# Attention steps: diagonals and the output's high part on ScalarE, VectorE's sums between the maxima, two products with V in a row

### Which function is being tuned?

```python
def gqa_dense(q, k, v):
    bsz, lq = q.shape[:2]
    qg = q.reshape(bsz, lq, N_KV_HEADS, Q_PER_KV, HEAD_DIM)
    s = jnp.einsum("bqkrd,bskd->bkrqs", qg, k, preferred_element_type=jnp.float32) * ATTN_SCALE
    p = jax.nn.softmax(s, axis=-1).astype(v.dtype)
    o = jnp.einsum("bkrqs,bskd->bqkrd", p, v)
    return o.reshape(bsz, lq, ATTN_WIDTH)
...
    o_l = blocked_attention(q_l, jnp.concatenate([k_l, k_c], axis=1), jnp.concatenate([v_l, v_c], axis=1))
...
    y_a = o_attn * jax.nn.silu(g_attn)
    y_s = rms_norm(y_ssd * jax.nn.silu(z), ssd_norm_g)
    return jnp.concatenate([y_a, y_s], axis=-1) @ w_out
```

### What does the change do?

ScalarE writes the shift diagonals, one activation with a per-partition scale for each of four heads, in place of one VectorE multiplication; ScalarE also copies the output's high part. The chunks of maxima are issued after score tiles 3, 7, 11, 15 and 17 instead of 1, 5, 9, 13 and 17, and the products with V of two pairs follow each other in steps that have maxima. VectorE's sums, reciprocal and low part get other places between the chunks.

```diff
@@ -1987,14 +1987,15 @@
     GROUPS_ALL = OWN_TILES * N_KV
     CHUNKS = [(512 * x, min(512, TOK - 512 * x)) for x in range(-(-TOK // 512))]
     N_CH = Q_PER_KV // 2 * len(CHUNKS)
-    MAX_AT = (1, 5, 9, 13, 17)
+    MAX_AT = (3, 7, 11, 15, 17)
     SHIFT_ROW, ODD = HEAD_DIM, HEAD_DIM
-    FOLD_AT, SHIFT_AT = 9, 13
+    PAIRS_AT = {3: (1, 3), 7: (5, 7), 11: (9, 11), 15: (13, 15), 17: (17,)}
+    FOLD_AT, DIAG_AT, SHIFT_AT, FIRST_SHIFT_AT, HIGH_AT = 9, 5, 13, 11, 16
     HI_SLOTS, LO_SLOTS, Q_SLOTS = 3, 2, 4
     PAIRS, SLOTS, LAG = TILES // 2, 4, 4
     POOL_PAIRS, DVE_PAIRS = (0, 1, 2, 5, 6, 8), (3, 4, 7)
     POOL_ADDS, DVE_ADDS = len(POOL_PAIRS) - 1, 3
-    LATE_SUMS, PAIR_SUMS, OUTPUTS = (3, 3), (5, 9), (7, 9, 9)
+    LATE_SUMS, PAIR_SUMS, RECIP_AT, LOW_AT = (1, 1), (3, 7), 5, 9
     with ExitStack() as ctx:
         def sb(name, shape, dt=F32):
             return ctx.enter_context(nc.sbuf_tensor("at_" + name, shape, dt))
@@ -2058,7 +2059,15 @@
 
         def shift_at(st):
 
-            return SHIFT_AT if st.scores else 1
+            return SHIFT_AT if st.scores else FIRST_SHIFT_AT
+
+        def diag_at(st, r):
+
+            return DIAG_AT + r if st.scores else 0
+
+        def high_at(st):
+
+            return HIGH_AT if st.scores else fold_at(st) + 1
 
         def fold_at(st):
 
@@ -2260,7 +2269,7 @@
 
             def spread_shift(st):
 
-                pe.wait_ge(diag_done, st.m + 2)
+                pe.wait_ge(diag_done, Q_PER_KV * (st.m + 2))
                 if st.fold:
 
                     pe.wait_ge(read_fold, st.m)
@@ -2317,8 +2326,9 @@
                     if st.maxima and u in MAX_AT:
                         for c in range(2):
                             score_for_max(st, 2 * MAX_AT.index(u) + c)
-                    if u % 2 and ((u < LAG and st.fold) or (u > LAG and st.scores)):
-                        add_values(st, u)
+                    for odd in (PAIRS_AT.get(u, ()) if st.maxima else (u,) * (u % 2)):
+                        if (odd < LAG and st.fold) or (odd > LAG and st.scores):
+                            add_values(st, odd)
                     if st.fold and u == fold_at(st):
                         if not st.scores:
                             first_products(0)
@@ -2332,6 +2342,21 @@
 
         @block.scalar
         def _(act):
+            def shift_diagonal(st, r):
+                if r == 0:
+
+                    act.wait_ge(top_done, st.m + 2)
+                    if st.later(0):
+
+                        act.wait_ge(spread_done, st.m + 1)
+                act.activation(diag[:, r], keep["ident"][:], ACT.Copy, scale=neg_top[:, r:r + 1]).then_inc(diag_done, 1)
+
+            def high_output(st):
+                m = st.m - 1
+
+                act.wait_ge(o32_done, m + 1)
+                act.activation(part_of(m, 0), gated[:].rearrange("p (j t) -> p j t", t=P), ACT.Copy).then_inc(hi_done, 1)
+
             def wait_for_slot(st, u):
 
                 last = PAIRS * st.m + u // 2 - SLOTS
@@ -2377,6 +2402,11 @@
                         act.activation(w_raw[:, w_early.index(k)], w_raw[:, w_early.index(k)], ACT.Copy,
                                        scale=keep["cols"][:, ROW_SSDG + k - KD:ROW_SSDG + k - KD + 1]).then_inc(
                                            w_scaled, 1)
+                    for r in range(Q_PER_KV):
+                        if st.shift and u == diag_at(st, r):
+                            shift_diagonal(st, r)
+                    if st.fold and u == high_at(st):
+                        high_output(st)
                     if st.shift and u == shift_at(st) + 1:
                         row = slice(SHIFT_ROW, SHIFT_ROW + 1)
 
@@ -2411,17 +2441,8 @@
                 dve.wait_ge(chunk_top, N_CH * (st.m + 2))
                 if st.later(0):
 
-                    dve.wait_ge(diag_done, st.m + 1)
+                    dve.wait_ge(diag_done, Q_PER_KV * (st.m + 1))
                 dve.tensor_reduce(neg_top[:], top[:], AX.X, ALU.max, negate=True).then_inc(top_done, 1)
-
-            def shift_diagonals(st):
-
-                dve.wait_ge(top_done, st.m + 2)
-                if st.later(0):
-
-                    dve.wait_ge(spread_done, st.m + 1)
-                dve.tensor_tensor(diag[:], bcast(keep["ident"][:], [(0, Q_PER_KV), (1, P)]),
-                                  bcast(neg_top[:], [(1, Q_PER_KV), (0, P)]), ALU.mult).then_inc(diag_done, 1)
 
             def sum_pairs(st, n):
 
@@ -2454,24 +2475,21 @@
                     dve.tensor_tensor(sum_all[:], sum_dve[:, 0:HEADS_Q], sum_dve[:, HEADS_Q:2 * HEADS_Q],
                                       ALU.add).then_inc(sum_done, 1)
 
-            def split_output(st, part):
+            def divisors(st):
                 m = st.m - 1
-                if part == 0:
-
-                    dve.wait_ge(read_fold, m + 1)
-                    if m:
-
-                        dve.wait_ge(o32_done, m)
-                    dve.reciprocal(recip[:], from_fold[:, 2 * P:4 * P]).then_inc(recip_done, 1)
-                elif part == 1:
-
-                    dve.wait_ge(o32_done, m + 1)
-                    dve.tensor_copy(part_of(m, 0), gated[:].rearrange("p (j t) -> p j t", t=P)).then_inc(hi_done, 1)
-                else:
-
-                    dve.wait_ge(hi_done, m + 1)
-                    dve.tensor_tensor(part_of(m, 1), gated[:].rearrange("p (j t) -> p j t", t=P),
-                                      part_of(m, 0).bitcast(F32), ALU.subtract).then_inc(lo_done, 1)
+
+                dve.wait_ge(read_fold, m + 1)
+                if m:
+
+                    dve.wait_ge(o32_done, m)
+                dve.reciprocal(recip[:], from_fold[:, 2 * P:4 * P]).then_inc(recip_done, 1)
+
+            def low_output(st):
+                m = st.m - 1
+
+                dve.wait_ge(hi_done, m + 1)
+                dve.tensor_tensor(part_of(m, 1), gated[:].rearrange("p (j t) -> p j t", t=P),
+                                  part_of(m, 0).bitcast(F32), ALU.subtract).then_inc(lo_done, 1)
 
             def body(st):
                 if st.shift:
@@ -2479,17 +2497,16 @@
                 for c in range(N_CH):
                     if st.maxima:
                         chunk_max(st, c)
-                    if st.shift and c == 0:
-                        shift_diagonals(st)
                     for part, at in enumerate(LATE_SUMS):
                         if st.fold and c == at:
                             late_sum(st, part)
                     for part, at in enumerate(PAIR_SUMS):
                         if st.scores and c == at:
                             sum_pairs(st, part)
-                    for part, at in enumerate(OUTPUTS):
-                        if st.fold and c == at:
-                            split_output(st, part)
+                    if st.fold and c == RECIP_AT:
+                        divisors(st)
+                    if st.fold and c == LOW_AT:
+                        low_output(st)
 
             steps(body)
```

### What did one profiled run look like?

The page is one execution under the profiler, slowest core; times in us unless marked ns, Lnnn a source line. Parts: engine busy times, 40 slices in busy tenths (PEclk is TensorE's granted clock), DMA queues, the critical chain, the costliest instruction groups (busy, mean ns, idle before and its releaser), DMA issues. The chain is left out here.

```text
span 948.6 us, 11663 instructions; the slowest of 8 cores (938.8 to 948.6 us)
## 1 busy us (share of the span) xinstructions
PE 835.5 (88%) x4353; PEld 606.4 (64%) x4353; DVE 647.7 (68%) x839; ACT 389.9 (41%) x687; POOL 176.1 (19%) x156
## 2 busy tenths in 40 slices
PE   4778789957999999999999949888599999899996
PEld 1267789956888888888888836555244333344475
DVE  1468988433576876786777636877867687767683
ACT  2375576341341565345543422101044334446351
POOL 0010111000100000000000000100346466657550
PEclk9989999978999999999999978999589899999999
DMA  6974222232265645755464557740933735000021
GB/s 211 315 253 133 62 68 62 63 87 78 66 137 110 189 144 104 177 141 150 126 153 117 161 162 264 293 87 0 220 68 114 189 114 138 12 12 7 0 89 45
DMA packets 111523, 116.73 MB, mean 123 GB/s; under 512 B 7753, under 2 KB 96745, under 8 KB 109291
## 3 DMA queue, kind: packets, MB, share of 16 engines
q1 hardware_dynamic: 94603, 98.68, 38.5%
q10 hardware_dynamic: 16864, 17.30, 5.4%
HBM read 89.45 MB, written 26.51 MB: 122 GB/s over the span
## 5 line engine op out<-in xcount | busy, mean ns | idle before, releaser
L2356 ACT ACTIVATE at_prob<-at_ps_s 128x512 f32<-128x512 f32 x144 | 81.1, 596 | 106.9 <-PE at_ps_s L2236 105.8
L718 PE MATMUL cm_acc<-h_hi,cm_w_hi 128*128 128x512 f32 (+1 forms) x320 | 118.6, 371 | 0.0
L2407 DVE TENSOR_REDUCE at_top<-ps_ssd 128x2 f32<-128x1024 f32 (+1 forms) x80 | 85.5, 1113 | 47.8 <-PE ps_ssd L2256 47.3
L719 PE MATMUL cm_acc<-h_lo,cm_w_hi 128*128 128x512 f32 (+1 forms) x320 | 117.8, 368 | 0.0
L1284 DVE SCALAR_TENSOR_TENSOR cm_y<-cm_cells,cols,cm_y 128x2336 f32<-128x2336 f32 x40 | 105.9, 2648 | 0.4
L720 PE MATMUL cm_acc<-h_hi,cm_w_lo 128*128 128x512 f32 (+1 forms) x280 | 103.1, 368 | 0.0
L2192 POOL TENSOR_TENSOR at_sum_pool<-at_sum_pool,at_prob 128x1024 f32<-128x1024 f32 x32 | 77.4, 2420 | 69.3 <-ACT at_prob L2356 68.3
L2283 PE MATMUL at_ps_o<-at_prob,at_v 128*64 128x512 f32 x288 | 81.2, 646 | 0.0
L718 PEld LDWEIGHTS cm_acc<-h_hi,cm_w_hi 128*128 128x128 f32 x320 | 60.4, 189 | 9.5
L719 PEld LDWEIGHTS cm_acc<-h_lo,cm_w_hi 128*128 128x128 f32 x320 | 60.4, 189 | 9.5
L1245 POOL TENSOR_TENSOR cm_cells<-cm_cells,cm_halo 128x14 f32<-128x14 f32 (+1 forms) x40 | 8.1, 234 | 292.4 <-ACT cm_cells L1088 292.4
(11 more groups left out here) (304 smaller groups left out, 2023.6 us busy)
## 6 DMA issues: line engine op xcount, KB each, us to landing
cm_w_raw<-in_w_in_dram SPq DMA_DIRECT2D x27, 512.0 KB, 8.0
xb_t<-cm_y ACTq DMA_DIRECT2D x10, 1152.0 KB, 4.8
ow_xb<-xb_t SPq DMA_DIRECT2D x8, 1280.0 KB, 8.1
staging<-in_ada_w_dram SPq DMA_DIRECT2D x4, 2048.0 KB, 24.3
x_low<-in_x_t_dram SPq DMA_DIRECT2D x4, 2048.0 KB, 20.4
ou_early_raw<-in_w_out_dram SPq DMA_DIRECT2D x16, 512.0 KB, 6.7
first_w<-in_w_in_dram SPq DMA_DIRECT2D x9, 512.0 KB, 7.8
cm_pair<-cs_rows SPq DMA_DIRECT2D x16, 256.0 KB, 9.5
```

What stands on the lines that cost most here:

```text
L718: pe.matmul(bank, w_hi[:, k], h_hi[:, k, tok:tok + width], start=(k == 0), stop=False)
L719: pe.matmul(bank, w_hi[:, k], h_lo[:, k, tok:tok + width], start=False, stop=False)
L2356: act.activation(pair_of(st.m, u // 2)[:, u % 2], ps_s[:, (u % 2) * HEADS_Q:(u % 2 + 1) * HEADS_Q], ACT.Exp).then_inc(exp_done, 1)
L2407: dve.tensor_reduce(top[:, r:r + 2, x:x + 1], pair, AX.X, ALU.max).then_inc(chunk_top, 1)
```

### How long did it take before?

| what | value |
|---|---|
| median of 2 runs | 960.22 us (957.18 to 963.25) |
| the profiled execution | 950.57 us, span 948.6 us |
| spans of the 8 cores | 938.8 to 948.6 us |
| granted TensorE clock, mean by core | 0.937 to 0.941 |
| busy over the span | PE 88%, DVE 68%, ACT 41%, POOL 19% |
| attention's first and last exponential start | 691.6 and 888.6 us |
| granted clock, 770 to 796 us (maxima in the step) | 0.93 |
| granted clock, 869 to 890 us (no maxima) | 1.00 |

### What did the forecast say?

TensorE was taken to set the pace in the six attention steps that score maxima. Relief of 16 us less 2.5 us for four score tiles in a row gave 13 us off 960: 947 us, range 939 to 957.

### What happened to the run time?

Change in run time: -1.3%.

| | before | changed |
|---|---|---|
| median | 955.14 us (951.81 to 963.25, 10 runs) | 943.83 us (939.46 to 991.72, 11 runs) |
| ratio | | 0.9874, 95% interval 0.9841 to 0.9907 |
| granted clock, core 7, 716 to 812 us | 0.93 | 1.00 |

The kernel is 1.3% faster, about 11.3 us. Slow executions, in which cores ran at a lower granted clock (the one of 991.72 us, for example), count in the medians and ranges but not in the ratios and intervals. In the profiled execution of the changed kernel cores 2 and 3 ran their output stage, behind attention, at a low granted clock (0.81 on core 3 from 880 us on, 0.98 on core 7), which made that stage 66.0 us long on core 3 against 58.9 on core 7; no other core and none of the later profiles shows it, so core 7 is compared with core 7 here.

What follows compares the result with a forecast made beforehand.

Steps and rivals of the forecast that it cites:

- a late VectorE held TensorE at the maxima: Six attention steps with maxima: TensorE waits for VectorE, 2.37 us in the step shown, while diagonals hold VectorE 1.95 us.
- one relief: Diagonals and high part off VectorE, sums in gaps of about 5 us: up to 2.7 us a step, 16 over six.
- The size of the wait: Steps with maxima: 26.5 us against 23.8 without waiting; the missing 2.7 are TensorE's waits and the lower clock after them.
- Four score tiles in a row: Steps with maxima, two PSUM banks: some 1.5 us of waits for exponentials; net cost 0.4 us a step, 2.5 in all.
- fewer switches: Steps with maxima: half as many switches between scores and products give back about 1.1 us a step.
- ScalarE's added work: Attention steps: ScalarE gets some 1.5 us more a step, but is busy under half of the time.
- The way it could have ended slower: Bare rows of four score tiles let the granted clock fall in each step: about 965 us; no separate chance given.

### Why was the prediction right?

It gave 947 us with a range of 939 to 957; the measured median is 943.83 us, with a gain of 11.3 us where it named 13. The main cause was named: a late VectorE held TensorE at the maxima. That the sum came so near is in part luck, as three errors below partly cancel: the stalls were larger than it had them, so were the waits in rows of four score tiles, and a loss in the last two steps was not in it.

**The cause.** In four of the eight attention steps VectorE had six operations in one uninterrupted queue at the turn of the step (last sum, high part, low part, negation, one maximum, diagonals), and TensorE, with two buffers for the maxima, waited 2.37 us for the maximum behind them and then ran for a while at the lower clock level. These steps took 27.7 us, 29.1 once, where an unstalled one takes 23.5. With the change they take 23.9, 23.9, 23.9 and 25.7, at full clock; the six steps with maxima fell from 157.7 to 144.1 us on core 7, 13.6 less.

**It is the queue at the turn that counts, not VectorE's load.** The diagonals and the high part on ScalarE alone, with everything else in its old place, brought the stalled steps to 24.3 us and the kernel to 942.34, where the kernel before took 953.22 beside it. The new places alone, with diagonals and high part still on VectorE, brought them to 23.9 (25.4 in m=5) and the kernel to 942.04, with VectorE busier than before (86.7 instead of 70.6 us of 96). Either half is enough to take away the stall. Which operation of the queue counted most, and how much of the second result is TensorE asking later for its buffers, was not separated. Together, as they stand in the changed kernel, the halves gave less than either: attention and the stage behind it are 257.0 us before, 245.7 in the changed kernel, 244.6 with ScalarE's part alone and 244.1 with the places alone (core 7 of one execution each; the kernel's times do not resolve differences of 1 to 2 us). Two costs came with the halves: the paired products with the places, and with ScalarE's part the copy ahead of the last exponential in the last two steps, told below. With both halves but one pair at a time it is 241.0, and the steps are 23.4 us, 0.9 less than with ScalarE's part alone; with the copy issued later it is 243.4. So the second half brings only what the first left over. The prediction put both down as one relief and did not see that they overlap. That did not touch its sum, since a wait can only be taken away once.

**The size of the wait.** The prediction spread 2.7 us over all six steps with maxima, from an average of 26.5 us. In the trace the first two had no stall (21.9 and 23.5 us) and the other four had 4.2 us or more: about 2.4 of waiting, the rest the low clock. The total came out near the 16 us predicted: four times 4.2 and 1.4 in the long one, where the clock stayed low for longer, make 18.2. The average hid where the loss was.

**Four score tiles in a row.** Predicted at 0.4 us a step net, waits for exponentials against fewer switches. With the products one pair at a time again the changed kernel's steps fell from 23.9 to 23.4, so 0.5 us; the run shows the net alone, not its two parts. This term held in the plain steps. It was too small in the first step (22.8 us, and 22.0 with single pairs) and in step m=5, where ScalarE also scales weights, 1.14 us each, between exponentials: the step was 25.7 us, and 23.8 with single pairs. There TensorE waited 0.79 and 0.43 us for exponentials in two rows of four, where it is 0.31 in a plain step. Over the six steps the pairs cost 4.7 us (144.1 less the 139.4 with single pairs) where the prediction had 2.5, and this took back the 2 us that the stalls were worth above its 16.

**What the sum left out.** ScalarE's added work, given as 1.5 us a step and measured at 2.0 (four diagonals of 0.40 and a copy of 0.42), was put at nothing in the sum because ScalarE was busy under half of the time. Its order mattered, not its share: in the two steps without maxima the copy of the high part stands ahead of the last exponential and waits for GpSimd's division, 1.75 us in the last. These steps grew by 0.7 and 2.7 us, while the stage behind them shrank by 1.1, a net loss of 2.3 us. With the copy issued behind the last exponential the last step was 18.3 instead of 21.2 us. So: 13.6 gained in the six steps, 2.3 lost behind them, 11.3.

**The way it could have ended slower** was that the rows of four would pull the clock down. They did not: the granted clock from 716 to 812 us was 1.00 in the changed kernel with waits of about 0.3 us, and 0.93 before with waits of 2.37.

### What carries over to other kernels?

Look for the longest uninterrupted queue on a helper engine next to the buffer hand-over it serves; moving operations out of that queue to another engine, or merely moving them and the hand-over to other places, is worth at most the wait plus the slow clock behind it, and doing both brings only what one left over, 0.9 us a step here. An engine that is half idle is still not free: an operation that waits for a third engine must stand behind the instruction that the critical engine needs next. Take step lengths one by one before an average is multiplied, since the steps that stall, the ones with side work and the last one differ.

### What did the runs show of the hardware?

The diagonals are a 0.68 us operation on VectorE (716.69 us in the kernel before) that took 1.95 us in the stalled steps. It began at 771.09, while GpSimd was adding from 770.11 for 2.38 us, and ended 0.55 us after that add, as in each of the stalled steps: it stood still until GpSimd was done. The high part's copy did the same at 767.92 (1.37 us, ending 0.15 us past GpSimd's fold; with GpSimd idle, at 900.18, it took 0.29), while the reductions of 1024 columns out of PSUM kept 1.21 to 1.23 us whatever GpSimd did. The Trainium skill, "SBUF — State Buffer", section "Who interferes with whom", says that a VectorE instruction with two SBUF inputs contends with a GpSimd instruction that reads SBUF, that for one in a two-port mode, which a copy can enter, whoever issues first holds the shared port pair for the whole instruction, and that reductions never contend; the trace agrees with each of the three. So 1.27 of the 1.95 us that the diagonals took on VectorE were waiting for GpSimd. The last sum, 1.97 us at the turn, took 1.22 elsewhere. So of the 5.9 us that sum, high part, low part, negation and diagonals take at the turn, 3.1 were waits for GpSimd (0.75, 1.08 and 1.27), more than the 2.37 us that TensorE waited. No run moved GpSimd's additions instead, so whether that alone would have removed the stall is open. On ScalarE the four diagonals took 0.38 to 0.42 us each, 1.6 in all.

A short wait was enough to bring TensorE's clock down: 2.37 us of waiting cost 4.2 us of step (27.7 less 23.5). With waits of 0.45 to 0.48 us instead, one in each of these steps, the steps took 24.3 us and the clock stayed at 1.00.
